# Hybrid conformer and pooling block on eight cores: layer norm two steps sooner, own PSUM banks for the map outputs, split first loads, seven more weight tiles in bf16 halves

## The chip, the cores and the metric

One Trainium2 chip, all 8 cores. Each core computes 128 of the 1024 tokens and streams all weights for itself; the cores exchange nothing. The metric is the device time of one execution in microseconds, that of the slowest core.

## The reference

One layer, D_MODEL 1024, D_FF 2816, float32:

```python
h = rmsnorm(x, norm_mix)
val, gate, pool_in, gate_a, gate_b = split(h @ w_in + b_in)       # 5 x 1024 columns
u = causal_dwconv(val * sigmoid(gate), taps=31)
ya = silu(layernorm(u)) @ conv_w_out
yb = grouped_maps(trailing_means(pool_in, 2/4/8/16) - pool_in) * scale
x = x + (sigmoid(gate_a) * ya + sigmoid(gate_b) * yb) @ mix_w_out
a, g = split(causal_dwconv(rmsnorm(x, norm_ffn) @ w_up, taps=3))
x = x + (gelu(a) * g) @ w_down
out = rmsnorm(x, norm_final)
```

## The kernel before

Channels lie on the partitions, tokens on the free axis (160 with the conv's halo, 130 from the pooling on, 128 at the end). The weights are one stream of 124 tiles of 128 x 1024 float32 (512 KB), in the order in which TensorE uses them. That order, `GROUPS`, is also the loop of every engine: g0, v0, g1, v1 ... (gate and value), b0..b7 (gate_b), p0..p7 (pool input), a0..a6 (gate_a), w0, w1 (the grouped maps), a7, o0..o7 (conv_w_out), x0..x7 (mix_w_out), and then triples u, u, d (two up tiles and the down tile of three pairs earlier), which end in d19, d20, d21. A step is an index n of this list; at step n each engine does, in program order, what its loop holds for n, and an engine that waits holds back all that is behind it.

**Native and split tiles.** A native tile is multiplied in float32 as it lies in `raw` (18 slots, filled by SyncE's queue, a slot is asked for again once its tile is used up). A split tile is first cut into two bf16 halves: ScalarE copies the high half to `w_hi` (`high_half`, L323), VectorE writes the remainder to `w_lo` (L497), both rings of 13; TensorE then does three bf16 products (L751 to L753) instead of one float32 product (L748; for down tiles L761 to L763 instead of L765). `HI_STEP` and `LO_STEP` say at which step each engine makes a half. The data side of a split product is also in halves: h (h_hi, h_lo), z, mg, and for down tiles `pr_hi` (ScalarE, L469) and `pr_lo` (GpSimd, L731), which have `PR` = 2 places. In the down tiles d0 to d21, those in `NATIVE_DOWNS` (0, 2, 4, 6, 7, 8, 10, 12, 13, 14, 16, 18) are native, the ten others split.

**ScalarE's loop in the last stage** is short and sets the order of its work at step n: the high halves for n; if n is an up tile, wait for TensorE to finish it and write its first tap (L454); if n-1 closed a pair, gelu (L460); if n-2 closed pair p and d_p is split, wait for the product of the pair (GpSimd, L724) and make `pr_hi`:

```python
i = SPLIT_DOWNS.index(p)
act.wait_ge(prod_done, p + 1)
if i >= PR:
    act.wait_ge(group_done, AT["d", SPLIT_DOWNS[i - PR]] + 1)
```

VectorE's loop there is: the low halves for n, then the two other taps of up tile n (L626).

**The middle.** The layer norm of the conv branch takes its mean ahead of p0 and its variance ahead of p5 (two products on TensorE, L740), the root at p5 (L332, with a table load), the reciprocal and the scaling on VectorE at p5 (L491, L553), silu at p6, p7, a0 (L369). z is cut into halves by ScalarE (L377) and VectorE (L565). The map outputs of w0, w1 are read from PSUM by VectorE in two batches of four (`yb`, L559), the first behind the low halves of step w1, the second behind those of step a7. Outputs take PSUM banks 0 to 5 in turn, so w3 shares a bank with o0 and o0 waits for the second batch. In the o tiles VectorE merges each output (L590, L592), in the x tiles it adds the residual (L580).

**The start.** x comes in two DMAs, then tile 0 and the rest. TensorE multiplies constants 13 times, adds up the squares of the first half of x, does the first half of g0, adds up the second half of the squares, and goes on with g0 and v0 on data not yet normalised.

Of the kernel before, what the change touches and what calls it, by code (L numbers as in the profile page):

```python
# [62 lines left out]

NATIVE_DOWNS = [c for c in range(FT - 2) if c % 2 == 0 or c in (7, 13)]
NATIVE = [AT[kind, c] for kind in "bp" for c in range(KT)] + [AT["x", c] for c in range(KT // 2)] + [AT["a", 0], AT["a", 1], AT["u", 5]] + [AT["d", c] for c in NATIVE_DOWNS]
SPLIT = [n for n, (kind, c) in enumerate(GROUPS) if kind in "bpaoxud" and n not in NATIVE]
# [11 lines left out]

WARM = 13
STAT_LAG = 2  # L80
# [49 lines left out]
for _kind, _c in GROUPS[:MIX_FROM]:  # L130
    OUTS += [("w", 2 * _c), ("w", 2 * _c + 1)] if _kind == "w" else [(_kind, _c)]
BANK_OF = {o: i % 6 for i, o in enumerate(OUTS)}
UP_BANKS = (0, 1, 2, 3, 6, 7)
for _kind, _c in GROUPS[MIX_FROM:]:
    if _kind in "oxu":
        OUTS.append((_kind, _c))

        BANK_OF[_kind, _c] = UP_BANKS[_c % len(UP_BANKS)] if _kind == "u" else _c % 4
DOWN_BANK, STAT_BANK, VAR_BANK = 4, 7, 6
# [11 lines left out]
def build(nc, x, par_in, gain_in, stream, out):  # L151
# [9 lines left out]
    with ctx:  # L161
# [6 lines left out]
        def sems(*names):  # L168
            return [sem(n) for n in names]
# [76 lines left out]
        def over_tiles(t, k):  # L246
            return t.unsqueeze(1).broadcast_to([P, k, t.shape[-1]])

        par_loaded, gain_loaded, out_stored, root_ready = sems(
            "par_loaded", "gain_loaded", "out_stored", "root_ready")  # L250
# [10 lines left out]
        sga_done, sgb_done, yb_done = sems("sga_done", "sgb_done", "yb_done")  # L261
        ln_mean, ln_d, ln_sqd, ln_var, ln_std, ln_inv, ln_n, z_done, z_hi_done, z_lo_done = sems(
            "ln_mean", "ln_d", "ln_sqd", "ln_var", "ln_std", "ln_inv", "ln_n", "z_done", "z_hi_done", "z_lo_done")
        down_bank_done = sem("down_bank_done")
# [27 lines left out]
        @block.sync  # L292
        def _(sp):
            for i, (k0, k1) in enumerate(HALVES):
                a = HEAD + k0 * T if i else 0
                sp.dma_start(head_t[:, a:HEAD + k1 * T], x[:, a:HEAD + k1 * T]).then_inc(x_loaded[i], 16)

            for n in range(NGROUPS):
# [8 lines left out]
                sp.dma_start(raw_of(n), stream[n * P:(n + 1) * P, :]).then_inc(raw_loaded[n % RAW], 16)  # L307
                if n == 2:
                    sp.dma_start(par[:, :], par_in).then_inc(par_loaded, 16)
            for h, done in ((1, res_v), (0, res_a)):  # L310

                sp.wait_ge(done, 1)
                sp.dma_start(out[:, h * BANK:(h + 1) * BANK], half(res, h)).then_inc(out_stored, 16)
            sp.wait_ge(out_stored, 16 * DOWN_BANKS)

        @block.scalar
        def _(act):
# [36 lines left out]

            for n, (kind, c) in enumerate(GROUPS[:MIX_FROM]):
                if n == SQUARE_AT:
# [13 lines left out]
                if n + 1 in Z_AT:  # L370

                    k0, k1 = QUARTERS[Z_AT.index(n + 1)]
                    if k0 == 0:

                        act.wait_ge(group_done, AT["a", 1] + 1)
                    act.wait_ge(z_done, k1)
                    act.activation(z_hi[:, k0:k1, :], z[:, k0:k1, :], ACT.Copy).then_inc(z_hi_done, 1)  # L377
# [110 lines left out]
        def _(vec):  # L488
# [28 lines left out]

            for n, (kind, c) in enumerate(GROUPS[:MIX_FROM]):
                if n in POOLED_AT:
                    g = POOLED_AT.index(n)  # L520
# [21 lines left out]
                if n == DIFF_AT:  # L542

                    vec.wait_ge(ln_mean, 1)
                    for k0, k1 in HALVES:
                        vec.tensor_tensor(acc[:, k0:k1, :], acc[:, k0:k1, :], over_tiles(bank(STAT_BANK, 0, N), k1 - k0),
                                          ALU.subtract).then_inc(ln_d, 1)
                if n == INV_AT:

                    invert(N, ln_std, ln_inv)  # L550
                    vec.wait_ge(ln_inv, 1)
                    for k0, k1 in HALVES:
                        vec.tensor_tensor(acc[:, k0:k1, :], acc[:, k0:k1, :], over_tiles(rstd[:, 0:N], k1 - k0), ALU.mult).then_inc(ln_n, 1)  # L553
                if n in YB_AT:

                    for m in range(*HALVES[YB_AT.index(n)]):
                        vec.wait_ge(group_done, AT["w", m // (KT // 2)] + 1)
                        vec.wait_ge(sgb_done, m + 1)
                        vec.scalar_tensor_tensor(sgb[:, m, :], place(("w", m // 2), N, m % 2 * N), par1("scale", m),  # L559
                                                 sgb[:, m, :], ALU.mult, ALU.mult).then_inc(yb_done, 1)  # L560
                if n in Z_AT:
# [80 lines left out]
        def _(pool):  # L642
# [35 lines left out]
            for n, (kind, c) in enumerate(GROUPS[:MIX_FROM]):  # L678
# [56 lines left out]
        def _(pe):  # L735
# [64 lines left out]
            for n, (kind, c) in enumerate(GROUPS[:MIX_FROM]):  # L800
# [35 lines left out]
            for n in range(MIX_FROM, FFN_FROM):  # L836
# [106 lines left out]
```

## Time and profile before

| | |
|---|---|
| median of 3 runs (range) | 231.34 us (231.17 to 231.85) |
| the profiled execution: its own time | 233.63 us |
| its span on the slowest core, core 2 | 231.8 us |
| spans of cores 0 to 7 | 229.0, 226.9, 231.8, 228.1, 228.8, 226.3, 229.4, 228.3 us |
| mean granted TensorE clock, lowest and highest core | 0.980 (core 2), 1.000 (core 5) |

The time of an execution is the span of its slowest core and 1.8 us around it. The profiled execution is 2.3 us above the median of the others.

### The profile page before, as it was taken

The numbers are of one execution on the slowest core, as the hardware profiler recorded it, in microseconds if no ns is written. First come the engines' busy times: TensorE is split into PE (matmuls) and PEld (weight loads), VectorE is DVE, ScalarE is ACT, GpSimd is POOL, SyncE is SP. The second block draws the span as 40 slices with busy tenths as digits, with TensorE's granted clock in tenths as the row PEclk, the third lists the DMA queues.
The fourth block names the chain that finished last, engine by engine and source line by source line (L and its number), as shares of the span: only waits on it lengthen the run. The fifth ranks groups of instructions, "written<-read, shape, count | busy, mean of one in ns | idle before, by whom it ended". The sixth has DMA issues, their size and how long they took to land.

```text
span 231.8 us, 5848 instructions; the slowest of 8 cores (226.3 to 231.8 us)
## 1 busy us (share of the span) xinstructions
PE 215.6 (93%) x2304; PEld 191.6 (83%) x2304; DVE 186.7 (81%) x267; ACT 167.5 (72%) x354; POOL 101.7 (44%) x81
## 2 busy tenths in 40 slices
PE   8779999999999999299999999999999999999990
PEld 8679999999999999299998898688678777767740
DVE  0379999998706979935899889999998997899972
ACT  5177989988248999417568698779687785787773
POOL 0018999999039940003366006541444224333330
PEclk9999999999999999869999999999999999999997
DMA  6899999999999999999999979999999999990002
GB/s 138 295 314 346 336 333 340 348 309 310 339 329 356 316 356 336 298 312 318 353 317 327 345 250 284 305 339 332 348 336 349 336 296 304 317 358 23 3 0 90
DMA packets 18746, 67.45 MB, mean 291 GB/s; under 512 B 2080, under 2 KB 2080, under 8 KB 18720
## 3 DMA queue, kind: packets, MB, share of 16 engines
q1 hardware_dynamic: 18720, 67.09, 87.7%
q8 instruction: 18, 0.29, 0.5%
q14 instruction: 8, 0.07, 0.2%
HBM read 66.56 MB, written 0.52 MB: 289 GB/s over the span
## 4 chain that ended last, share of the span: by engine, by line
PE 46%; DVE 28%; DMA 13%; ACT 9%; issue 2%; SPq 1%; DVEq 0%; ACTq 0%
PE ps L748 20%; DVE w_lo L497 18%; DMA raw<-in_stream 13%; PE ps L751 7%; PE ps L752 6%; PE ps L753 6%; PE ps L765 5%; DVE shared L626 5%; ACT w_hi L323 2%; ACT shared L369 1%; PE ps L761 1%; PE ps L763 1%; PE ps L762 1%; ACT shared L454 1%; DVE shared L582 1%
## 5 line engine op out<-in xcount | busy, mean ns | idle before, releaser
L497 DVE TENSOR_TENSOR w_lo<-raw,w_hi 128x1024 bf16<-128x1024 f32 x71 | 88.4, 1260 | 8.1 <-ACT w_hi L323 8.0
L323 ACT ACTIVATE w_hi<-raw 128x1024 bf16<-128x1024 f32 x71 | 74.2, 1047 | 4.1 <-DMA raw<-in_stream 4.0
L751 PE MATMUL ps<-h_lo,w_hi 128*128 128x130 bf16 x368 | 64.2, 220 | 2.2 <-DVE w_lo L497 1.2
L748 PE MATMUL ps<-xg,raw 128*128 128x160 f32 (+2 forms) x512 | 64.7, 289 | 0.0
L748 PEld LDWEIGHTS ps<-xg,raw 128*128 128x128 f32 x512 | 64.4, 190 | 0.0
L753 PE MATMUL ps<-h_hi,w_lo 128*128 128x130 bf16 x368 | 64.1, 219 | 0.0
L752 PE MATMUL ps<-h_hi,w_hi 128*128 128x130 bf16 x368 | 64.1, 219 | 0.0
L724 POOL TENSOR_TENSOR shared<-shared 128x128 f32<-128x128 f32 x22 | 26.4, 1202 | 57.8 <-DVE shared L626 29.8
L686 POOL TENSOR_TENSOR shared<-glu,par 128x2470 f32<-128x2470 f32 x8 | 38.1, 4816 | 17.2 <-DVE glu L531 17.2
L751 PEld LDWEIGHTS ps<-h_lo,w_hi 128*128 128x128 bf16 x368 | 35.8, 97 | 9.0 <-DVE w_lo L497 5.3
L752 PEld LDWEIGHTS ps<-h_hi,w_hi 128*128 128x128 bf16 x368 | 35.9, 98 | 3.8 <-issue 3.6
L541 DVE TENSOR_REDUCE acc<-shared 128x130 f32<-128x4030 f32 x8 | 34.8, 4349 | 1.6 <-POOL shared L686 1.6
L408 ACT ACTIVATE shared<-glu,par 128x130 f32<-128x130 f32 x96 | 32.7, 514 | 4.1 <-DVE glu L531 3.9
L753 PEld LDWEIGHTS ps<-h_hi,w_lo 128*128 128x128 bf16 x368 | 35.6, 97 | 0.0
L626 DVE SCALAR_TENSOR_TENSOR shared<-ps,par,shared 128x128 f32<-128x128 f32 x82 | 28.3, 348 | 6.2 <-ACT shared L454 4.8
L454 ACT ACTIVATE shared<-ps,par 128x128 f32<-128x128 f32 x41 | 18.4, 451 | 12.2 <-PE ps L753 12.2
L765 PE MATMUL ps<-raw,shared 128*128 128x512 f32 x48 | 23.2, 606 | 0.0
L751 PE MATMUL ps<-xg,w_hi 128*128 128x130 bf16 x88 | 17.3, 237 | 4.3 <-issue 4.3
L752 PE MATMUL ps<-xg,w_hi 128*128 128x130 bf16 x88 | 17.3, 236 | 0.0
L753 PE MATMUL ps<-xg,w_lo 128*128 128x130 bf16 x88 | 17.3, 236 | 0.0
L707 POOL TENSOR_TENSOR shared<-shared 128x130 bf16<-128x130 f32 x8 | 4.6, 574 | 24.8 <-ACT shared L423 24.8
L751 PEld LDWEIGHTS ps<-xg,w_hi 128*128 128x128 bf16 x88 | 9.4, 107 | 4.4 <-issue 4.4
(114 smaller groups left out, 280.7 us busy)
## 6 DMA issues: line engine op xcount, KB each, us to landing
raw<-in_stream SPq DMA_DIRECT2D x124, 512.0 KB, 15.2
glu<-in_gain SPq DMA_DIRECT2D x1, 512.0 KB, 15.2
out<-sg SPq DMA_DIRECT2D x2, 256.0 KB, 2.2
head<-in_x SPq DMA_DIRECT2D x1, 352.0 KB, 3.4
par<-in_par SPq DMA_DIRECT2D x1, 328.0 KB, 12.5
head<-in_x SPq DMA_DIRECT2D x1, 320.0 KB, 5.6
```

The costliest lines, as they stand in the source:

```text
L323: act.activation(half_of(w_hi, n), raw_of(n), ACT.Copy).then_inc(hi_done, 1)
L408: act.activation(conv[m % CONV_BUFS][:, :, k], glu[:, m, k:k + N], ACT.Identity, bias=par1("conv_b", m) if k == 0 else 0.0, scale=par1("co ...
L497: vec.tensor_tensor(half_of(w_lo, m), raw_of(m), half_of(w_hi, m), ALU.subtract).then_inc(lo_done, 1)
L541: vec.tensor_reduce(acc[:, m, :], conv[m % CONV_BUFS], mybir.AxisListType.X, ALU.add).then_inc(added, 1)
L626: vec.scalar_tensor_tensor(up_conv[:, c % (2 * FR), :], u[:, k:k + OWN], par1("ffn_w", f * FTAPS + k), up_conv[:, c % (2 * FR), :], ALU.mu ...
L686: pool.tensor_tensor(conv[c % CONV_BUFS][:, :, ACT_TAPS:TAPS].rearrange("p n k -> p k n"), windows(glu[:, c, ACT_TAPS:ACT_TAPS + N], POOL_ ...
L724: pool.tensor_tensor(prod[:, p % FR, :], up_conv[:, (c - 1) % (2 * FR), :], up_conv[:, c % (2 * FR), :], ALU.mult).then_inc(prod_done, 1)
L748: return nc.tensor.matmul(dst, raw_of(n)[:, j * P:(j + 1) * P], x[0], start=start, stop=stop, skip_group_check=shared)
L751: nc.tensor.matmul(dst, hi, x_lo, start=start, stop=False, skip_group_check=shared)
L752: nc.tensor.matmul(dst, hi, x_hi, start=False, stop=False, skip_group_check=shared)
L753: return nc.tensor.matmul(dst, lo, x_hi, start=False, stop=stop, skip_group_check=shared)
L765: mm = nc.tensor.matmul(down_acc(h), x[0], half(raw_of(n), h), start=False, stop=c == FT - 1, skip_group_check=True)
```

## The change

It touches five places.

- Start: x half 0, half of tile 0, x half 1, other half of tile 0, each in its own DMA; g0 begins on the first half of its weights. VectorE squares the second half of x in two pieces; 10 constant products instead of 13; ScalarE's queue issues a DMA of 64 pieces of 64 bytes out of the first eight tiles into a buffer that nothing reads.
- Layer norm: mean ahead of p1, variance ahead of p3 (four products, and one GpSimd addition fewer), a root's table load by itself at p0, root, reciprocal and scaling at p3, silu at p4 to p6. VectorE does the mean, the scaling and yb of a step ahead of its low halves.
- Banks: w0..w3 take banks 4 to 7, a tiles and o, x tiles the banks 0 to 3 from 2 on.
- a0, a1, x2, x3 become split tiles, and `HI_FIRST` sets the steps of the high halves of the a tiles, of x2..x7 and u0..u4; the low half is due one step later. x2 is high at o0, x3 and x4 at o1, x5 at o2, x6 at o3, x7 at o4 (before, x4 to x7 were at o4 to o7).
- d14, d16, d18 become split tiles, so that all down tiles from d14 on are split.

```diff
-NATIVE_DOWNS = [c for c in range(FT - 2) if c % 2 == 0 or c in (7, 13)]
-NATIVE = ... + [AT["x", c] for c in range(KT // 2)] + [AT["a", 0], AT["a", 1], AT["u", 5]] + ...
+MIX_NATIVE = 2
+NATIVE_DOWNS = [c for c in range(14) if c % 2 == 0 or c in (7, 13)]
+NATIVE = ... + [AT["x", c] for c in range(MIX_NATIVE)] + [AT["u", 5]] + ...
-WARM = 13
+WARM = 10
-MEAN_BEFORE = AT["p", 0]
+MEAN_BEFORE = AT["p", 1]
+ROOT_AT = AT["p", 0]
-VAR_BEFORE = AT["p", 5]
-STD_AT = AT["p", 5]
-INV_AT = AT["p", 5]
-SWISH_AT = [AT["p", 6], AT["p", 7], AT["a", 0]]
+VAR_BEFORE = AT["p", 3]
+STD_AT = AT["p", 3]
+INV_AT = AT["p", 3]
+SWISH_AT = [AT["p", 4], AT["p", 5], AT["p", 6]]
+HI_FIRST = {("a", 0): ("p", 2), ("a", 1): ("p", 3), ("a", 2): ("p", 4), ("a", 3): ("p", 5), ("a", 4): ("p", 6), ("a", 5): ("p", 7), ("a", 6): ("p", 7), ("a", 7): ("a", 0),
+            ("x", 2): ("o", 0), ("x", 3): ("o", 1), ("x", 4): ("o", 1), ("x", 5): ("o", 2), ("x", 6): ("o", 3), ("x", 7): ("o", 4),
+            ("u", 0): ("o", 7), ("u", 1): ("x", 0), ("u", 2): ("x", 1), ("u", 3): ("x", 2), ("u", 4): ("x", 3)}
...
+    if GROUPS[_g] in HI_FIRST:
+        _hi = AT[HI_FIRST[GROUPS[_g]]]
+        _lo = _hi + 1
...
-BANK_OF = {o: i % 6 for i, o in enumerate(OUTS)}
+BANK_OF = {o: {"w": 4 + o[1], "a": (o[1] + 2) % 4}.get(o[0], i % 6) for i, o in enumerate(OUTS)}
...
                 sp.dma_start(head_t[:, a:HEAD + k1 * T], x[:, a:HEAD + k1 * T]).then_inc(x_loaded[i], 16)
+                done = first_loaded if i == 0 else raw_loaded[0]
+                sp.dma_start(raw[:, k0 * P:k1 * P], stream[0:P, k0 * P:k1 * P]).then_inc(done, 16)
...
+            act.dma_start(first_rows[:, :], stream[0:8 * P:16, 0:16]).then_inc(rows_read, 16)
...
-                    after(pool.tensor_tensor(ln_sq[:, 0:4, :], ln_sq[:, 0:4, :], ln_sq[:, 4:8, :], ALU.add))
-                    pool.tensor_tensor(ln_sq[:, 0:2, :], ln_sq[:, 0:2, :], ln_sq[:, 2:4, :], ALU.add).then_inc(sq_summed, 1)
+                    pool.tensor_tensor(ln_sq[:, 0:4, :], ln_sq[:, 0:4, :], ln_sq[:, 4:8, :], ALU.add).then_inc(sq_summed, 1)
...
-                    output_tile(n, (kind, c), (mg_hi, mg_lo), 0, (lambda k: (mg_lo_done, k + 1)) if c == KT // 2 else None)
+                    output_tile(n, (kind, c), (mg_hi, mg_lo), 0, (lambda k: (mg_lo_done, k + 1)) if c == MIX_NATIVE else None)
```

## Rows read from the trace of the kernel before

**Rows 1.** The page: busy time by engine, and DMA's busy tenths in 40 slices.
```profile
PE 215.6 (93%) x2304; PEld 191.6 (83%) x2304; DVE 186.7 (81%) x267; ACT 167.5 (72%) x354; POOL 101.7 (44%) x81
...
DMA  6899999999999999999999979999999999990002
```

**Rows 2.** Waits, whole span: engine and line, for whom, us in total, times, longest.
```profile
PE ps L751 <- issue: 4.3, 1, 4.3
...
ACT w_hi L323 <- DMA raw<-in_stream: 4.0, 2, 3.3
```

**Rows 3.** Timeline of TensorE, core 2, v0: start us, us, operation, idle before.
```profile
13.19 2.44 PE L748 MATMUL ps<-sg,raw 128*128 128x160 f32 x16 [1.34 <-DMA raw<-in_stream]
```

**Rows 4.** Timeline of TensorE, core 1, the mean ahead of p0.
```profile
59.95 0.49 PE L740 MATMUL ps<-acc,mean_w 128*128 128x130 f32 x2 [0.60 <-DVE acc L541]
```

**Rows 5.** Timeline of TensorE, core 2: variance, maps, first o tile.
```profile
71.06 0.61 PE L740 MATMUL ps<-shared,mean_w 128*128 128x130 f32 x4
...
87.84 4.17 PE L748 MATMUL ps<-pooled,raw 128*128 128x130 f32 x32
...
97.96 0.27 PE L751 MATMUL ps<-xg,w_hi 128*128 128x130 bf16 x1 [4.29 <-issue]
```

**Rows 6.** Windows of TensorE, core 2: stretch, length, busy, clock, DMA share, GB/s.
```profile
92.10:93.50 1.40, 1.36 (x24) 1.00 1.06 354
97.90:100.70 2.80, 2.74 (x26) 0.50 0.94 316
```

**Rows 7.** Window of core 1, its stand at the first o tile; busy of five engines.
```profile
93.00:98.00 5.00, 2.59 (x46) 2.62 (x47) 4.18 (x10) 0.31 (x1) 0.00 (x0) 1.00 1.01 279
```

**Rows 8.** Timeline of VectorE, core 2, from the layer norm to x7.
```profile
76.88 1.99 DVE L553 TENSOR_TENSOR acc<-acc,rstd 128x520 f32<-128x520 f32 x2
...
94.55 1.13 DVE L559 SCALAR_TENSOR_TENSOR sg<-ps,par,sg 128x130 f32<-128x130 f32 x4
...
110.94 1.22 DVE L497 TENSOR_TENSOR w_lo<-raw,w_hi 128x1024 bf16<-128x1024 f32 x1
112.08 0.28 DVE L590 TENSOR_TENSOR shared<-ps,sg 128x130 f32<-128x130 f32 x1
...
113.30 0.29 DVE L580 TENSOR_TENSOR shared<-ps,head 128x130 f32<-128x130 f32 x1 [0.61 <-PE ps L748]
...
126.51 0.29 DVE L580 TENSOR_TENSOR shared<-ps,head 128x130 f32<-128x130 f32 x1
```

**Rows 9.** Groups by line: the residual's products: busy us, mean ns, idle before.
```profile
L833 PE MATMUL ps<-par,shared 128*128 128x128 f32 x16 | 3.4, 294 | 0.5 <-DVE shared L580 0.5
```

**Rows 10.** Timeline of VectorE, core 2, the last triples.
```profile
204.15 2.61 DVE L497 TENSOR_TENSOR w_lo<-raw,w_hi 128x1024 bf16<-128x1024 f32 x2
...
210.67 0.74 DVE L626 SCALAR_TENSOR_TENSOR shared<-ps,par,shared 128x128 f32<-128x128 f32 x2 [0.34 <-ACT shared L454]
...
213.10 2.61 DVE L497 TENSOR_TENSOR w_lo<-raw,w_hi 128x1024 bf16<-128x1024 f32 x2
...
222.08 2.61 DVE L497 TENSOR_TENSOR w_lo<-raw,w_hi 128x1024 bf16<-128x1024 f32 x2
```

**Rows 11.** Timeline of ScalarE, core 2, the end.
```profile
219.62 0.31 ACT L469 ACTIVATE pr_hi<-shared 128x128 bf16<-128x128 f32 x1
219.83 1.04 ACT L323 ACTIVATE w_hi<-raw 128x1024 bf16<-128x1024 f32 x1
220.90 0.46 ACT L454 ACTIVATE shared<-ps,par 128x128 f32<-128x128 f32 x1
...
224.03 0.31 ACT L469 ACTIVATE pr_hi<-shared 128x128 bf16<-128x128 f32 x1 [1.52 <-PE ps L763]
...
226.61 0.60 ACT L477 ACTIVATE shared<-ps 128x512 f32<-128x512 f32 x1
```

**Rows 12.** The chain that ended last, down tiles: start us, us, what.
```profile
220.87 1.77 PE ps L765 x4
```

**Rows 13.** Timeline of GpSimd, core 2, the last pair.
```profile
222.58 1.02 POOL L724 TENSOR_TENSOR shared<-shared 128x128 f32<-128x128 f32 x1 [2.15 <-ACT shared L460]
```

More of the change, by code:

```diff
@@ L60 @@
 MIX_FROM, FFN_FROM = AT["o", 0], AT["u", 0]
-NATIVE_DOWNS = [c for c in range(FT - 2) if c % 2 == 0 or c in (7, 13)]
-NATIVE = [AT[kind, c] for kind in "bp" for c in range(KT)] + [AT["x", c] for c in range(KT // 2)] + [AT["a", 0], AT["a", 1], AT["u", 5]] + [AT["d", c] for c in NATIVE_DOWNS]
+MIX_NATIVE = 2
+NATIVE_DOWNS = [c for c in range(14) if c % 2 == 0 or c in (7, 13)]
+NATIVE = [AT[kind, c] for kind in "bp" for c in range(KT)] + [AT["x", c] for c in range(MIX_NATIVE)] + [AT["u", 5]] + [AT["d", c] for c in NATIVE_DOWNS]
 SPLIT = [n for n, (kind, c) in enumerate(GROUPS) if kind in "bpaoxud" and n not in NATIVE]
@@ L136 @@
         OUTS.append((_kind, _c))
-        BANK_OF[_kind, _c] = UP_BANKS[_c % len(UP_BANKS)] if _kind == "u" else _c % 4
+        BANK_OF[_kind, _c] = UP_BANKS[_c % len(UP_BANKS)] if _kind == "u" else (_c + 2) % 4
 DOWN_BANK, STAT_BANK, VAR_BANK = 4, 7, 6
@@ L247, in over_tiles @@
             return t.unsqueeze(1).broadcast_to([P, k, t.shape[-1]])
-        par_loaded, gain_loaded, out_stored, root_ready = sems(
-            "par_loaded", "gain_loaded", "out_stored", "root_ready")
+        par_loaded, gain_loaded, out_stored, root_ready, first_loaded = sems(
+            "par_loaded", "gain_loaded", "out_stored", "root_ready", "first_loaded")
         x_loaded = [sem(f"x_loaded{i}") for i in range(len(HALVES))]
@@ L261, in build @@
         sga_done, sgb_done, yb_done = sems("sga_done", "sgb_done", "yb_done")
-        ln_mean, ln_d, ln_sqd, ln_var, ln_std, ln_inv, ln_n, z_done, z_hi_done, z_lo_done = sems(
-            "ln_mean", "ln_d", "ln_sqd", "ln_var", "ln_std", "ln_inv", "ln_n", "z_done", "z_hi_done", "z_lo_done")
+        ln_mean, ln_root, ln_d, ln_sqd, ln_var, ln_std, ln_inv, ln_n, z_done, z_hi_done, z_lo_done = sems(
+            "ln_mean", "ln_root", "ln_d", "ln_sqd", "ln_var", "ln_std", "ln_inv", "ln_n", "z_done", "z_hi_done", "z_lo_done")
         down_bank_done = sem("down_bank_done")
@@ L296, in _ @@
                 sp.dma_start(head_t[:, a:HEAD + k1 * T], x[:, a:HEAD + k1 * T]).then_inc(x_loaded[i], 16)
-            for n in range(NGROUPS):
+                done = first_loaded if i == 0 else raw_loaded[0]
+                sp.dma_start(raw[:, k0 * P:k1 * P], stream[0:P, k0 * P:k1 * P]).then_inc(done, 16)
+            for n in range(1, NGROUPS):
                 m = n - RAW
@@ L307, in _ @@
                 sp.dma_start(raw_of(n), stream[n * P:(n + 1) * P, :]).then_inc(raw_loaded[n % RAW], 16)
+                if n == 8:
+                    sp.wait_ge(rows_read, 16)
                 if n == 2:
@@ L355, in _ @@
             for n, (kind, c) in enumerate(GROUPS[:MIX_FROM]):
+                if n == ROOT_AT:
+                    act.activation(std[:, 0:1], eps[:, :], ACT.Sqrt).then_inc(ln_root, 1)
                 if n == SQUARE_AT:
@@ L361, in _ @@
                 if n == STD_AT:
+                    act.wait_ge(ln_root, 1)
                     deviation(N, VAR_BANK, ln_var, ln_std)
@@ L373, in _ @@
                     if k0 == 0:
-                        act.wait_ge(group_done, AT["a", 1] + 1)
+                        act.wait_ge(group_done, AT["p", 7] + 1)
                     act.wait_ge(z_done, k1)
@@ L502, in _ @@
             vec.wait_ge(x_loaded[1], 16)
-            vec.tensor_tensor(sq[:, k0:k1, :], xs[:, k0:k1, :], xs[:, k0:k1, :], ALU.mult).then_inc(sq_v, 1)
+            for q0, q1 in QUARTERS[2:]:
+                vec.tensor_tensor(sq[:, q0:q1, :], xs[:, q0:q1, :], xs[:, q0:q1, :], ALU.mult).then_inc(sq_v, 1)
             for k in range(k0, k1):
@@ L518, in _ @@
             for n, (kind, c) in enumerate(GROUPS[:MIX_FROM]):
+                if n == DIFF_AT:
+                    vec.wait_ge(ln_mean, 1)
+                    for k0, k1 in HALVES:
+                        vec.tensor_tensor(acc[:, k0:k1, :], acc[:, k0:k1, :], over_tiles(bank(STAT_BANK, 0, N), k1 - k0),
+                                          ALU.subtract).then_inc(ln_d, 1)
+                if n == INV_AT:
+                    invert(N, ln_std, ln_inv)
+                    vec.wait_ge(ln_inv, 1)
+                    for k0, k1 in HALVES:
+                        vec.tensor_tensor(acc[:, k0:k1, :], acc[:, k0:k1, :], over_tiles(rstd[:, 0:N], k1 - k0), ALU.mult).then_inc(ln_n, 1)
+                if n in YB_AT:
+                    for m in range(*HALVES[YB_AT.index(n)]):
+                        vec.wait_ge(group_done, AT["w", m // (KT // 2)] + 1)
+                        vec.wait_ge(sgb_done, m + 1)
+                        vec.scalar_tensor_tensor(sgb[:, m, :], place(("w", m // 2), N, m % 2 * N), par1("scale", m),
+                                                 sgb[:, m, :], ALU.mult, ALU.mult).then_inc(yb_done, 1)
                 if n in POOLED_AT:
@@ L541, in _ @@
                         vec.tensor_reduce(acc[:, m, :], conv[m % CONV_BUFS], mybir.AxisListType.X, ALU.add).then_inc(added, 1)
[L542 to L560, printed above, removed]
                 if n in Z_AT:
@@ L804, in _ @@
                 elif n == VAR_BEFORE:
-                    mean(bank(VAR_BANK, 0, N), [(ln_sq[:, k, :], (sq_summed, 1)) for k in range(2)], ln_var)
-                weights_ready(n)
+                    mean(bank(VAR_BANK, 0, N), [(ln_sq[:, k, :], (sq_summed, 1)) for k in range(4)], ln_var)
+                if n == 0:
+                    pe.wait_ge(first_loaded, 16)
+                else:
+                    weights_ready(n)
                 if kind != "w":
@@ L812, in _, with halfway @@
                     if n == 0:
+                        def halfway():
+                            mean(bank(STAT_BANK, 0, T), [(sq[:, k, :], (sq_v, (k - KT // 2) // 2 + 1)) for k in range(KT // 2, KT)], n1_mean, False)
+                            weights_ready(0)
                         output_tile(n, (kind, c), [xu], a, lambda k: (x_gained_a, k + 1) if k < KT // 2 else (x_gained, k - KT // 2 + 1),
-                                    lambda: mean(bank(STAT_BANK, 0, T), [(sq[:, k, :], (sq_v, 1)) for k in range(KT // 2, KT)], n1_mean, False))
+                                    halfway)
                         continue
@@ L821, in _ @@
                 for q in (2 * c, 2 * c + 1):
-                    pe.wait_ge(*evicted(before_in_bank((kind, q))))
+                    before = before_in_bank((kind, q))
+                    if before:
+                        pe.wait_ge(*evicted(before))
+                    else:
+                        pe.wait_ge(ln_std, 1)
+                        pe.wait_ge(ln_d, len(HALVES))
                     pe.wait_ge(pooled_done, q + 1)
```

1 line of the change is left out of this document (added).

## The prediction

> **What bounds the kernel now.** I read the page first: TensorE is busy for 93% of the span, VectorE 81%, ScalarE 72%, and the DMA engines nearly all the way to the last tenth [rows 1]. So neither share names the bound, and I went on to the waits. ScalarE, the first to touch a split tile's weights, waited for the stream twice only [rows 2]: DMA is busy because it runs ahead, and an engine that gets faster meets it later, not at once. The timelines then show three regimes. In the first 90 us TensorE runs almost without a gap. At the first o tile it stands for 4.29 us [rows 5]; the second batch of yb, which frees o0's bank, stands on VectorE behind the low halves of the steps before (first batch at 94.55 [rows 8]; one low half and the second batch follow, to about 97.9). Then TensorE runs on at half clock: 24 products, one tile, fit in 1.36 us at clock 1.00, and 26 records fill 2.74 us at 0.50, the lower level of 1.2 GHz [rows 6]. In the u, u, d triples VectorE binds: two triples, one with a split and one with a native down tile, take 8.95 us from 204.15 to 213.10 and 8.98 us from there to 222.08, with 0.34 us of idle shown between [rows 10]. TensorE needs 4 x 1.36 us for the up tiles, 1.77 us for the native down tile [rows 12] and some 1.3 us for the split one: 8.5 us.
>
> **The start.** The same bytes come before tile 1, so v0 on core 2, which waited 1.34 us for it to 13.19 [rows 3], gains nothing. A core whose tile 1 is in time can have g0 done about 1 us sooner: the first half of g0 waits for half a tile. The tiny DMA costs nothing I can see (nobody reads its buffer); bounds 0 and 1.3 us of gain. On such a core the mean ahead of p0 also waited for the last conv sum, 0.60 us [rows 4]; a step later that wait goes.
>
> **Layer norm.** The variance comes two p steps sooner and has two products more (0.4 us): on core 2 at 67.3 instead of 71.06 [rows 5], since the mean only changes places with p0. The table load stands at p0, where ScalarE has time. So root, reciprocal and scaling follow directly: the scaling ends near 71.6 instead of 78.9 [rows 8]. This alone moves no product of TensorE: it buys VectorE seven microseconds to begin its low halves in.
>
> **The middle.** The banks take away the wait for yb (4.29 us) and with it the fall of the clock; a0, a1 save 0.4 us each (1.8 against 1.36). That would be up to 8 us. But VectorE now has a longer list ahead of the last merge. From 71.6: 22 low halves (a0 to a7, o0 to o7, x2 to x7; before, x6 and x7 came after the last merge and a0, a1, x2, x3 not at all) at 1.14 (110.94 to 112.08 [rows 8]) are 25.1 us, two yb batches at 1.13 are 2.3, eight merges at 0.6 are 4.8, the z halves and pooled steps (eight at about 0.36, estimated from the same kind of operation) 2.9: 35.1 us, end 106.7. ScalarE's high halves come in the same stretch, some of them just in time, and those of x4 to x7 are asked for three to five groups sooner and may meet the stream: I add 2 us, bounds 0 and 5. The last merge is near 108.7, so x0 is done at 109.0, 4.0 us sooner than before (just ahead of 113.30 [rows 8]). From there to the last x tile: x1 1.8 and six split tiles at 1.36 and 0.28 for the residual's product (16 records in 3.4 us [rows 9], partly hidden) are 11.6 us, and VectorE, which has no low half left at x5 to x7, follows at once; before it was 13.2 us (113.30 to 126.51 [rows 8]). Gain 1.6 us. Middle: 5.6 us on core 2, bounds 1.5 and 8.5. All that follows in the FFN keeps its pace and its shift: VectorE and TensorE bind there, and the stream is ahead.
>
> **The down tiles.** The plain price first: each of d14, d16, d18 saves TensorE 0.45 us and costs VectorE 1.3 (2.61 for two [rows 10]), ScalarE 0.95 + 0.2, GpSimd 0.5. VectorE's part of a triple is then 2.54 + 0.64 + 1.14 + 0.65 = 4.97 us against 4.48. But I count the wait it adds as well. `pr_hi` of pair p waits until the split down tile two places back in `SPLIT_DOWNS` is done, as `PR` is 2. Before, that was long past (for 19 it was d15). Now from d14 on every down tile is split, so the pair p waits for d_(p-2), and by the loop's order ScalarE comes to this wait at the first up tile of a triple, while d_(p-2) is the *end* of the same triple. ScalarE stands there until TensorE has done the second up tile and the down tile. Queued behind: the next high half, the first tap of the second up tile, gelu, the high half of the next down tile. For them wait VectorE's taps, behind these (in order) the low halves of the next triple's second up tile and down tile, and for those TensorE. That makes a ring from one down tile to the next: down tile done, 0.1; `pr_hi` 0.21 (219.62 to 219.83 [rows 11]); high half 0.95; tap to VectorE's start 0.49 (as 220.90 and the taps behind it); taps 0.65 (0.74 with their overlap [rows 10]); two low halves 2.61 [rows 10]; start 0.06; down tile 1.3: 6.35 us. The other path, through the up tile (low half 1.22, up tile 1.36, down tile 1.3), is equally long. Before, a triple took 4.48 us. Rings: d14 to d15, to d16, to d17, to d18, 4 x 1.87 = 7.5 us. Behind d18 the pair 20 holds ScalarE in the same way: `pr_hi`, high half of d20, tap, high half of d21, gelu (0.1 + 0.2 + 0.95 + 0.35 + 1.0 + 0.3 = 2.9), product on GpSimd 1.02 [rows 13], `pr_hi` 0.3, `pr_lo` 0.6, a start of 0.3, down tile 1.3: 6.4 us, against 226.61 - 222.64 = 4.0 us [rows 11, 12]: 2.4 us. d14 itself ends 0.5 us sooner. Sum of the tail: 7.5 + 2.4 - 0.5 = +9.4 us. The trace has this wait once, where three split down tiles follow each other at the end: ScalarE stood 1.52 us for d19 before the last `pr_hi` [rows 11]. Bounds: below, VectorE's mere extra work with all waits hidden, 3 x 1.3 less 1.4 saved by TensorE, +2; above, +12 if the high halves too come one step late.
>
> **Sum.** Core 2's span: 231.8 - 0 - 5.6 + 9.4 = 235.6, and with 1.8 around it 237.4 us. This execution stands 2.3 us above the median of 231.34; core 2 lost most by the clock and by its late tile 1. A core such as core 1 (226.9) did not lose the clock, gains 1 + 0.6 at the start and only some 1.3 in the middle, where VectorE's list now ends soon after it did: 226.9 - 2.9 + 9.4 = 233.4. Core 0 (229.0), in between, 234.3. The slowest core of a usual execution should be near 234.2, time 236.0 us, 2% slower.
>
> **The rivals.**
> - *Ring as above, middle gains 3 to 6* (chance 0.62): 236.0, own range 233.5 to 238.5.
> - *The ring costs little* (0.12), the other side: the wait for `pr` is over before ScalarE's queue matters, because the second up tile and the down tile are quick. It decides at the point where the four rings and the end cost less than the middle's 4.5 us: a ring under 5.3 us. Then 231.3 - 4.5 + 2 = 229. Against it: the ring's durations are each a row, and nothing in it overlaps.
> - *The clock falls in the tail* (0.13). In each ring TensorE works 4.0 of 6.35 us, with one gap of some 2 us. Before the fall at the o tiles it stood for 4.29 us [rows 5, 6]; on core 1, whose TensorE worked 2.59 of 5 us at the same place, the clock stayed at 1.00, its upper level of 2.4 GHz [rows 7]. So 2 us should not do it, but it comes five times. Where it falls, up tile and down tile take up to twice their 2.65 us: two falls, +4, 240; five, +10 at most.
> - *The middle gives nothing back* (0.10): high halves of x4 to x7 wait for the stream, the merges queue behind their low halves: gain 1, time 239.
> - Rest, small effects that cancel, within 0.3% (0.03).
>
> The Trainium skill, TensorE: Matmul & The Clock Gate, "HAM oscillation — how this bites in real kernels", describes a loop in which every wait throttles TensorE again, so that each round starts at half clock; by that rule the third case would be the likely one, and each of the five rounds would cost up to 2.65 us. The rows here bear it out for one long wait and not for the shorter one.
>
> **How the numbers follow.** Likeliest 236.0. With the third and fourth case inside, the range is 232 to 240.5; the second case and the far end of the third stay out. A change of under 0.3% (0.7 us) can't be told from none here. Faster 0.12, same 0.03, slower 0.85.
>
> **What would show it.** Right: an idle of 2 us or more ahead of ScalarE's `pr_hi` (L469), put down to TensorE's last down product, five times from about 200 us on; down tiles some 6.3 us apart; no gap at the first o tile and clock 1.00 there; x0 done near 109 on a core like core 2, VectorE without idle before it. Wrong: triples of 5 us or less at the end, or a gap that has moved to x0 or x2.

## The result, and the profile after

The changed kernel takes 238.33 us, median of 9 runs (237.87 to 240.67); the kernel before, beside it, 231.45 us, median of 10 (230.72 to 231.85). It is 6.9 us slower by the medians; by the means, which the ratio goes by, 7.3 (ratio 1.031, 95% interval 1.028 to 1.034). Some executions run at a granted clock of 0.8 to 0.93 on some or all of their cores and take longer, whatever the kernel, so only executions of one kind are compared below, and where cores 4 to 7 alone lost their clock, a kernel is measured by the slowest of cores 0 to 3. The profiled execution took 238.12 us, 235.9 us of it the span of core 7; the other cores have 234.9 to 235.6 us.

The page of the kernel after, busy time by engine and the granted clock in 40 slices, against [rows 1]:

```profile
PE 213.6 (91%) x2340; PEld 187.9 (80%) x2340; DVE 195.8 (83%) x275; ACT 174.5 (74%) x365; POOL 104.4 (44%) x83
...
PEclk9999999999999999999999999999999999999999
```

VectorE has 9.1 us more to do, ScalarE 7.0, TensorE 2.0 less. The clock row has a 9 in each slice: the fall at the first o tile is gone and none has come at the end. Next the waits of core 7, whole span (engine and line, for whom, us in total, times, longest); before, the first of them had one stand, of 1.52 us [rows 11]:

```profile
ACT pr_hi L487 <- PE ps L781: 12.2, 5, 2.5
DVE shared L645 <- ACT shared L472: 11.2, 12, 1.5
...
ACT w_hi L336 <- DMA raw<-in_stream: 3.1, 5, 1.2
```

ScalarE stands five times for TensorE's last down product (L781), and behind it VectorE's taps stand for ScalarE's. The timeline of ScalarE on core 7 shows where, against [rows 11] (start us, us, operation, idle before):

```profile
197.77 0.31 ACT L487 ACTIVATE pr_hi<-shared 128x128 bf16<-128x128 f32 x1 [2.25 <-PE ps L781]
...
204.29 0.31 ACT L487 ACTIVATE pr_hi<-shared 128x128 bf16<-128x128 f32 x1 [2.48 <-PE ps L781]
...
210.82 0.31 ACT L487 ACTIVATE pr_hi<-shared 128x128 bf16<-128x128 f32 x1 [2.48 <-PE ps L781]
...
217.34 0.31 ACT L487 ACTIVATE pr_hi<-shared 128x128 bf16<-128x128 f32 x1 [2.48 <-PE ps L781]
217.56 1.04 ACT L336 ACTIVATE w_hi<-raw 128x1024 bf16<-128x1024 f32 x1
218.51 0.44 ACT L472 ACTIVATE shared<-ps,par 128x128 f32<-128x128 f32 x1
...
223.87 0.31 ACT L487 ACTIVATE pr_hi<-shared 128x128 bf16<-128x128 f32 x1 [2.48 <-PE ps L781]
...
227.72 0.31 ACT L487 ACTIVATE pr_hi<-shared 128x128 bf16<-128x128 f32 x1 [1.10 <-POOL shared L742]
...
230.69 0.60 ACT L495 ACTIVATE shared<-ps 128x512 f32<-128x512 f32 x1
```

The first five `pr_hi` are those of pairs 16 to 20, let go by the ends of d14 to d18: 6.52 us from one to the next, where a triple took 4.48 to 4.68. VectorE's timeline on the same core, one such round, against [rows 10] (`x2` is two operations in a row):

```profile
216.29 1.22 DVE L515 TENSOR_TENSOR w_lo<-raw,w_hi 128x1024 bf16<-128x1024 f32 x1
218.98 0.74 DVE L645 SCALAR_TENSOR_TENSOR shared<-ps,par,shared 128x128 f32<-128x128 f32 x2 [1.48 <-ACT shared L472]
219.64 2.61 DVE L515 TENSOR_TENSOR w_lo<-raw,w_hi 128x1024 bf16<-128x1024 f32 x2
222.17 0.72 DVE L645 SCALAR_TENSOR_TENSOR shared<-ps,par,shared 128x128 f32<-128x128 f32 x2
```

It stands 1.48 us at the first taps. TensorE's timeline, core 7, from the end of d15, two rounds earlier, has the two stands that a round has there:

```profile
203.82 0.38 PE L781 MATMUL ps<-w_lo,pr_hi 128*128 128x512 bf16 x1
204.51 0.23 PE L769 MATMUL ps<-h_lo,w_hi 128*128 128x130 bf16 x1 [0.31 <-DVE w_lo L515]
...
207.86 0.23 PE L769 MATMUL ps<-h_lo,w_hi 128*128 128x130 bf16 x1 [1.81 <-DVE w_lo L515]
```

Reading one round across the three engines, from the end of d17 at 217.26: `pr_hi` 217.34, high half 217.56, tap 218.51, VectorE's taps 218.98, its two low halves 219.64 to 222.25, down tile, next `pr_hi` 223.87. No engine works all through it; each hands on to the next.

Windows of core 7: stretch, length, busy of TensorE, its weight load, VectorE, ScalarE, GpSimd, then clock, DMA share, GB/s. The first is the place of [rows 7], the second the rest of the o tiles, the third four rounds at the end:

```profile
93.00:98.00 5.00, 5.00 (x93) 5.00 (x90) 4.93 (x11) 2.45 (x3) 0.00 (x0) 1.00 0.95 286
98.00:103.00 5.00, 3.57 (x64) 3.42 (x62) 4.93 (x8) 4.12 (x7) 3.33 (x3) 1.00 1.01 341
197.70:223.80 26.10, 17.60 (x216) 12.91 (x216) 19.84 (x29) 16.18 (x28) 5.69 (x8) 1.00 0.34 119
```

At the first o tile TensorE no longer stands. In the next five microseconds it works 3.57 of 5: it stands 1.43 us ahead of o6, for VectorE's merge (L609), and VectorE is busy in both windows. VectorE's timeline of the same stretch, against [rows 8]:

```profile
67.45 0.97 DVE L509 RECIPROCAL rstd<-std 128x130 f32<-128x130 f32 x1 [4.03 <-ACT std L345]
68.45 1.45 DVE L549 TENSOR_TENSOR acc<-acc,rstd 128x520 f32<-128x520 f32 x2
69.83 4.42 DVE L515 TENSOR_TENSOR w_lo<-raw,w_hi 128x1024 bf16<-128x1024 f32 x3
...
93.17 1.14 DVE L555 SCALAR_TENSOR_TENSOR sg<-ps,par,sg 128x130 f32<-128x130 f32 x4
...
107.86 0.29 DVE L611 TENSOR_TENSOR shared<-shared,sg 128x130 f32<-128x130 f32 x1
108.74 0.29 DVE L599 TENSOR_TENSOR shared<-ps,head 128x130 f32<-128x130 f32 x1 [0.58 <-PE ps L766]
```

Between 67.45 and the last merge at 107.86 it is idle for 0.32 and 0.40 us only. x0 is done at 108.7.

Where it went, from the times at which TensorE finished a tile, in us. Core 1 kept its clock before; core 2 was the slowest then [rows 5], and core 7 is the slowest now:

```
tile      before            after
       core 1  core 2   core 1  core 2  core 7
g0       11.8    11.9     10.5    10.8    10.5
g2       20.5    22.2     20.2    19.8    21.0
b7       58.7    60.4     58.4    58.0    59.2
p7       76.8    77.6     76.0    75.7    76.9
o0       96.9   100.7     92.9    92.5    93.7
x0      108.3   113.3    107.9   107.5   108.7
x7      120.4   125.4    119.2   118.8   120.2
u0      124.3   129.3    122.4   122.0   123.2
d13     194.9   199.8    192.8   192.4   193.7
d21     221.6   226.6    229.8   229.4   230.7
```

Up to d13 the change gains 6.1 us from the slowest core to the slowest, 7.4 on core 2 and 2.1 on core 1. From d13 to d21 it takes 37.0 us on every core, where it took 26.7: +10.2.

### The profile page after: what moved, and what is told of

The parts are those of the page before. It is cut to its first block, busy times and chain, and to the rows that moved or that the text cites. A ratio compares the mean times of both kernels' runs of the same rounds, so it can differ in the third digit from the quotient of the medians.

```text
span 235.9 us, 5956 instructions; the slowest of 8 cores (234.9 to 235.9 us)
## 1 busy us (share of the span) xinstructions
PE 213.6 (91%) x2340; PEld 187.9 (80%) x2340; DVE 195.8 (83%) x275; ACT 174.5 (74%) x365; POOL 104.4 (44%) x83
## 4 chain that ended last, share of the span: by engine, by line
PE 50%; DVE 27%; ACT 8%; DMA 5%; issue 4%; SPq 2%; POOLq 0%; POOL 0%; ACTq 0%; DVEq 0%
PE ps L766 24%; DVE w_lo L515 17%; PE ps L769 6%; DMA raw<-in_stream 5%; PE ps L770 5%; PE ps L771 5%; PE ps L783 5%; DVE shared L645 4%; ACT w_hi L336 2%; PE ps L779 1%; PE ps L781 1%; PE ps L780 1%; ACT shared L472 1%; ACT shared L387 1%; SPq L318 1%
## 5 line engine op out<-in xcount | busy, mean ns | idle before, releaser
L515 DVE TENSOR_TENSOR w_lo<-raw,w_hi 128x1024 bf16<-128x1024 f32 x78 | 98.3, 1281 | 1.0 <-ACT w_hi L336 1.0
L336 ACT ACTIVATE w_hi<-raw 128x1024 bf16<-128x1024 f32 x78 | 81.5, 1048 | 3.1 <-DMA raw<-in_stream 3.1
L769 PE MATMUL ps<-h_lo,w_hi 128*128 128x130 bf16 x384 | 67.2, 220 | 10.1 <-DVE w_lo L515 9.4
L766 PE MATMUL ps<-xg,raw 128*128 128x160 f32 (+2 forms) x480 | 61.6, 290 | 0.7 <-DMA raw<-in_stream 0.6
L766 PEld LDWEIGHTS ps<-xg,raw 128*128 128x128 f32 x480 | 60.8, 190 | 1.1 <-DMA raw<-in_stream 1.1
L472 ACT ACTIVATE shared<-ps,par 128x128 f32<-128x128 f32 x41 | 18.3, 450 | 7.0 <-PE ps L771 7.0
L749 POOL TENSOR_TENSOR pr_lo<-shared,pr_hi 128x128 bf16<-128x128 f32 x13 | 9.3, 715 | 20.0 <-ACT pr_hi L487 20.0
L783 PE MATMUL ps<-raw,shared 128*128 128x512 f32 x36 | 17.4, 606 | 0.0
L487 ACT ACTIVATE pr_hi<-shared 128x128 bf16<-128x128 f32 x13 | 4.0, 309 | 17.7 <-PE ps L781 12.2
L725 POOL TENSOR_TENSOR shared<-shared 128x130 bf16<-128x130 f32 x8 | 7.7, 962 | 20.2 <-ACT shared L441 20.2
L769 PE MATMUL ps<-xg,w_hi 128*128 128x130 bf16 x88 | 15.2, 220 | 1.6 <-DVE shared L609 1.4
## 6 DMA issues: line engine op xcount, KB each, us to landing
glu<-in_gain SPq DMA_DIRECT2D x1, 512.0 KB, 12.5
```

Of the source, the lines that this page charges most:

```text
L336: act.activation(half_of(w_hi, n), raw_of(n), ACT.Copy).then_inc(hi_done, 1)
L515: vec.tensor_tensor(half_of(w_lo, m), raw_of(m), half_of(w_hi, m), ALU.subtract).then_inc(lo_done, 1)
L766: return nc.tensor.matmul(dst, raw_of(n)[:, j * P:(j + 1) * P], x[0], start=start, stop=stop, skip_group_check=shared)
L769: nc.tensor.matmul(dst, hi, x_lo, start=start, stop=False, skip_group_check=shared)
L783: mm = nc.tensor.matmul(down_acc(h), x[0], half(raw_of(n), h), start=False, stop=c == FT - 1, skip_group_check=True)
```

## The experiments

My theory was the prediction's: ScalarE's wait for the place of `pr_hi` makes the end slower, the banks make the middle faster. The rivals were that the end is slow by VectorE's added low halves, whatever the places, and that the middle's gain isn't the banks'.

**Three places for `pr` in the changed kernel.** The added low halves stay and the wait goes.

```diff
-PR = 2
+PR = 3
```

> The changed kernel with PR = 3 places for pr_hi and pr_lo, nothing else. Theory (ring over the two places): pair p then waits for the down tile three pairs back, which is done by then; ScalarE's idle ahead of pr_hi goes, triples at the end fall from 6.5 us to about 5.0 us (VectorE's 4.97 us of work), the end comes 6.5 to 8 us sooner: about 231, ratio to before 0.99 to 1.00. Rival (the extra low halves of d14, d16, d18 on VectorE are the cost, not the wait): nothing much changes, 236 or more, triples stay above 6 us.

Measured 230.58 us (230.22 to 230.99), ratio to before 0.996 (0.994 to 0.997): 7.8 us under the changed kernel. ScalarE's timeline of its core 0:

```profile
205.01 0.31 ACT L487 ACTIVATE pr_hi<-shared 128x128 bf16<-128x128 f32 x1
...
209.97 0.31 ACT L487 ACTIVATE pr_hi<-shared 128x128 bf16<-128x128 f32 x1
...
214.92 0.31 ACT L487 ACTIVATE pr_hi<-shared 128x128 bf16<-128x128 f32 x1
...
219.87 0.31 ACT L487 ACTIVATE pr_hi<-shared 128x128 bf16<-128x128 f32 x1 [2.07 <-POOL shared L742]
```

No stand for TensorE is left, and a triple takes 4.95 us. From d13 to d21 all eight cores take 29.1 us, where the changed kernel takes 37.0 and the kernel before 26.7. So the wait is 7.9 of the 10.2 us by the traces, 7.8 by the times; a changed number of places, with not one operation fewer, undoes it.

**The down tiles as before, the rest as changed.**

```diff
-NATIVE_DOWNS = [c for c in range(14) if c % 2 == 0 or c in (7, 13)]
+NATIVE_DOWNS = [c for c in range(FT - 2) if c % 2 == 0 or c in (7, 13)]
```

> The changed kernel with the down tiles as before (d14, d16, d18 native). Theory: the whole tail cost goes (10.2 us by the trace), leaving the gain of start and middle: about 228, ratio 0.98 to 0.99. Rival (the middle gave nothing and the loss lies elsewhere too): 231 or more.

Measured 228.32 us (228.18 to 228.5), ratio 0.986 (0.985 to 0.988): 10.0 us under the changed kernel. All that stands ahead of the down tiles is together worth 3.2 us (ratio 0.986 of 231.6).

**The down tiles alone, in the kernel before.** The same line the other way round.

```diff
-NATIVE_DOWNS = [c for c in range(FT - 2) if c % 2 == 0 or c in (7, 13)]
+NATIVE_DOWNS = [c for c in range(14) if c % 2 == 0 or c in (7, 13)]
```

> The kernel before with d14, d16, d18 split and nothing else. Theory: the ring alone, +9.5 to +10.5 us: about 241.5, ratio 1.04 to 1.045. Rival (the ring hurts only with the other changes, whose shift brings the stream close): 234 or less.

Measured 242.03 us (241.71 to 242.91), ratio 1.046 (1.043 to 1.049): +10.4 us. ScalarE's timeline on its core 2 has the same step of 6.52 us:

```profile
208.26 0.31 ACT L469 ACTIVATE pr_hi<-shared 128x128 bf16<-128x128 f32 x1 [2.48 <-PE ps L763]
...
214.78 0.31 ACT L469 ACTIVATE pr_hi<-shared 128x128 bf16<-128x128 f32 x1 [2.48 <-PE ps L763]
```

From d13 to d21 it too takes 37.0 us on every core. So the two parts of the change add: the down tiles cost 10.4 by themselves, 10.0 inside the change.

**The down tiles alone, with three places.** Both lines above, in the kernel before.

```diff
-PR = 2
+PR = 3
-NATIVE_DOWNS = [c for c in range(FT - 2) if c % 2 == 0 or c in (7, 13)]
+NATIVE_DOWNS = [c for c in range(14) if c % 2 == 0 or c in (7, 13)]
```

> The kernel before with d14, d16, d18 split and PR = 3. Theory: what stays is VectorE's plain load, 3 x 1.3 us less some idle and TensorE's saving: +1.5 to +3 us, about 233.5. Rival (halving more down tiles is a gain once the wait is gone): 231 or less.

Measured 234.38 us (233.56 to 234.59), ratio 1.013 (1.011 to 1.014): +2.75 us is what remains without the wait (29.1 us from d13 to d21, +2.4). VectorE's timeline on its core 2 gives the pace, 4.96 us from one pair of low halves to the next, with no idle between them:

```profile
206.56 2.61 DVE L497 TENSOR_TENSOR w_lo<-raw,w_hi 128x1024 bf16<-128x1024 f32 x2
209.10 0.72 DVE L626 SCALAR_TENSOR_TENSOR shared<-ps,par,shared 128x128 f32<-128x128 f32 x2
209.74 1.22 DVE L497 TENSOR_TENSOR w_lo<-raw,w_hi 128x1024 bf16<-128x1024 f32 x1
210.87 0.73 DVE L626 SCALAR_TENSOR_TENSOR shared<-ps,par,shared 128x128 f32<-128x128 f32 x2
211.52 2.61 DVE L497 TENSOR_TENSOR w_lo<-raw,w_hi 128x1024 bf16<-128x1024 f32 x2
```

The rival thus has a true part, a quarter of the loss: with or without the wait these three tiles don't pay, as VectorE was full there already.

**The banks alone, in the kernel before.** The a tiles and w0 to w3 in their new banks, the o and x tiles from bank 2 on, and the wait of the w tiles that goes with it.

```diff
-BANK_OF = {o: i % 6 for i, o in enumerate(OUTS)}
+BANK_OF = {o: {"w": 4 + o[1], "a": (o[1] + 2) % 4}.get(o[0], i % 6) for i, o in enumerate(OUTS)}
...
-        BANK_OF[_kind, _c] = UP_BANKS[_c % len(UP_BANKS)] if _kind == "u" else _c % 4
+        BANK_OF[_kind, _c] = UP_BANKS[_c % len(UP_BANKS)] if _kind == "u" else (_c + 2) % 4
...
-                    pe.wait_ge(*evicted(before_in_bank((kind, q))))
+                    before = before_in_bank((kind, q))
+                    if before:
+                        pe.wait_ge(*evicted(before))
+                    else:
+                        pe.wait_ge(ln_std, 1)
+                        pe.wait_ge(ln_d, len(HALVES))
```

> The kernel before with the new banks for the a, w, o and x outputs and nothing else. Theory (the wait of o0 for yb and the clock lost behind it are nearly all that the middle had to give; the earlier layer norm only makes room for more low halves): no gap at o0, x0 done some 3 to 5 us sooner, about 227.5, as fast as the changed kernel with the old down tiles (228.3) or faster. Rival (the earlier layer norm and the split a0, a1, x2, x3 carry their part of the gain): 229.5 to 230.5.

By the slowest of cores 0 to 3, before: 229.6 us (median of 9 runs, 228.5 to 230.0); banks alone: 224.5 (7 runs, 224.0 to 225.3). That is -5.1 us. All of the change but its down tiles gives -4.2 by the same measure (225.4, its four runs 225.1 to 225.9, taken at another time, with 229.6 before then too). A window of its core 1, at the place of [rows 7]:

```profile
93.00:98.00 5.00, 5.00 (x90) 4.88 (x87) 4.86 (x14) 0.53 (x2) 0.35 (x1) 1.00 0.99 296
```

And x0 in VectorE's timeline of the same core:

```profile
105.40 0.29 DVE L580 TENSOR_TENSOR shared<-ps,head 128x130 f32<-128x130 f32 x1 [0.68 <-PE ps L748]
```

TensorE works all through, and x0 is done at 105.4; on the same core of the changed kernel it was done at 107.9.

**x tiles as before.** The kernel with the old down tiles, and x2, x3 native again, with the high halves of x and u where they were.

```diff
-MIX_NATIVE = 2
+MIX_NATIVE = 4
...
-            ("x", 2): ("o", 0), ("x", 3): ("o", 1), ("x", 4): ("o", 1), ("x", 5): ("o", 2), ("x", 6): ("o", 3), ("x", 7): ("o", 4),
-            ("u", 0): ("o", 7), ("u", 1): ("x", 0), ("u", 2): ("x", 1), ("u", 3): ("x", 2), ("u", 4): ("x", 3)}
+            }
```

> The changed kernel with the old down tiles, x2 and x3 native again and the steps of the halves of x4 to x7 and u0 to u4 by the old rule. Theory (VectorE's list ahead of the last merge is the bound of the middle): the gap of 1.4 us at o6 goes, x0 is done about 3 us sooner than the 108 of the old-down-tiles run, 1.5 to 2 us of it are paid back by the x tiles: 227 against 228.3. Rival (the early halves of x and u pay): 229 or more.

Measured: 225.28 and 226.30 us in the two runs with all cores at their full clock, spans of 222.4 to 223.1 us in the profiled one; by cores 0 to 3 223.4 us (8 runs, 222.9 to 224.1), -6.2 against before. This is the fastest version of the study, about 2.5 us under the one with the old down tiles and 12.5 under the changed kernel. VectorE's timeline on its core 3:

```profile
104.32 0.29 DVE L598 TENSOR_TENSOR shared<-ps,head 128x130 f32<-128x130 f32 x1 [0.58 <-PE ps L765]
```

x0 at 104.3 instead of 107.7 (the kernel with the old down tiles, core 3). Six low halves of x2 to x7 no longer stand on VectorE ahead of the last merge, and the last merge is what x0 waits for. The run takes back the split of x2 and x3 and the early halves of x4 to x7 and u0 to u4 all at once; it doesn't divide them.

The traces do divide what lies between this kernel and the banks alone. By the median of cores 0 to 3, p7 is done at 75.8 us here and at 76.7 there, and from p7 to x0 the two take 28.4 and 28.5 us. So their whole difference of about 1 us is there before a0 begins, in the start and the mean's step; the split of a0 and a1 and the earlier scaling gave x0 nothing in that company.

**The start as before**, and **the start without the small DMA**, each in the kernel with the old down tiles. The first has whole loads, 13 constant products and the squares in one piece; the second only this:

```diff
-                if n == 8:
-                    sp.wait_ge(rows_read, 16)
...
-            act.dma_start(first_rows[:, :], stream[0:8 * P:16, 0:16]).then_inc(rows_read, 16)
```

> The changed kernel with the old down tiles and the whole start as before. Theory (what g0 gains at the start is lost by v1 or g2, whose tiles are not there yet): 0 to 0.5 us slower than 228.3. Rival (the start term of the forecast, 1 us of gain): 229.3.

> The changed kernel with the old down tiles and without the DMA of 64 small pieces. Theory: no difference, 228.3. Rival (the small reads bring something of the stream sooner, tile 1 came at 10.3 to 10.8 us in the changed kernel and as late as 13.1 before): 0.5 to 2 us slower, and a late tile 1 on some core.

By the slowest of cores 0 to 3: start as before 225.7 us (9 runs, 225.1 to 226.1), no small DMA 225.3 (8 runs, 224.5 to 225.5; one run with all cores at full clock took 227.83, where the kernel with it took 228.18 to 228.5). Between these two the new start, less the small DMA, is worth 0.4 us, within the spread of either; against the kernel with the whole new start (225.4) it is 0.3. The small DMA is worth nothing that these runs can tell.

**Banks, x as before, x and start as before, once more**, timed against each other.

> The banks alone once more, for a comparison of whole chips. The cores of one die had spans of 223.4 to 225.2 us against 226.4 to 230.0 of the kernel before in the last call. Theory (the banks carry the middle's gain): about 227, ratio 0.98. Rival: above 229.

> Once more the changed kernel with old down tiles, x2 and x3 native and the old steps for the halves of x4 to x7 and u0 to u4. Theory (the early halves of x and u fill VectorE ahead of the last merge and cost 2 to 3 us): about 225.5, ratio 0.975, faster than the old-down-tiles run at 0.986. Rival: as that run, 228.

> As the run before, and the start too as before. Theory (the stream takes back what g0 gains): within 0.5 us of that run. Rival (the start is worth 1 us): 226.5 against 225.5.

With all eight cores at a clock of about 0.88, the kernel before takes 250.69 us. Ratios to it: banks alone 0.986 (0.984 to 0.989), x as before 0.982 (0.980 to 0.985), x and start as before 0.985 (0.983 to 0.987). The order is the one found above, but the intervals overlap, so these runs don't establish it: the medians of the last two differ by 0.3 us, and that of the banks alone lies 0.9 us above that of x as before.

**x as before, a third time**, for a time at full clock.

> The same kernel as in the second and the last call (old down tiles, x2 and x3 native, old steps for the halves of x4 to x7 and u0 to u4), for its time where the cores run at full clock: 225.5, ratio to before 0.975. If the early halves of x and u cost nothing: 228, as the run with the old down tiles alone.

It was not had: 244.34 against 248.94 us, cores 0 to 3 at a clock of 0.92 to 0.94, the others at 0.87 to 0.90. The kernel is the faster one there too; its time at full clock rests on the two runs above, so the tenths of its gain stay open.

## Why the prediction was right or wrong, by its steps

It said 236.0 us, 232 to 240.5, by the first case; the time was 238.33. Step by step:

- **The ring of the down tiles held, slightly short.** Forecast 6.35 us a round (its terms as written add up to 6.37), measured 6.52. The stations of the round above are those of the sum; `pr_hi` to high half 0.22, high half to tap 0.95, tap to VectorE 0.47, taps 0.66, two low halves 2.61. The term that was mis-sized is the down tile: 1.3 was its six products at their pace, but ScalarE is let go by the end of the last one, 1.47 us after the first began (202.73 to 204.20: 203.82 and 0.38 in the row). That the wait makes the ring and not the added work is shown by the two kernels with three places.
- **The tail in all** was forecast at +9.4 and came to +10.2, and +10.0 and +10.4 by the two kernels that differ in the down tiles alone. The four rounds cost 7.8 for a forecast of 7.5: they took 26.1 us, and before 18.3, not four times 4.48, since two of these triples took 4.68. The end behind d18 was put at 6.4 us and took 6.9 (223.8 to 230.7), +2.9 for +2.4: the `pr_lo` of the last pair took 0.95 us on GpSimd where 0.6 was taken, the down tile again 0.17 more. d14 was 0.5 us sooner, as forecast.
- **The bound of the plain work**, +2, was +2.75 (three places, down tiles alone); 4.97 us for VectorE's part of a triple was 4.95.
- **The gap and the clock at the first o tile went** as forecast. The experiment with the banks alone shows that they did it: no layer norm moved, no tile split.
- **VectorE's list ahead of x0** has the 22 low halves that were counted. On core 7 it took 38.3 us (69.8 to 108.2) instead of 35.1. By the starts of its rows the first eight low halves took 11.0 us where 9.1 was taken, the z and pooled steps 3.7 instead of 2.9, the merges 4.4 instead of 4.8, one small operation (L595) that was not in the list 0.3, and the 2 us allowed for halves that come late were 0.7. On core 2, of which the forecast spoke, x0 came at 107.5 for a forecast of 109.0. It gained 5.8 us there for 4.0: 1.9 us were there at p7, mostly because core 2 did not stand for tile 1 in this execution (1.34 us before), and 3.9 came from p7 to x0. That core 7's 108.7 is so near 109.0 is luck in part.
- **The x tiles** gave what they were said to: VectorE's x7 stands 11.5 us behind its x0 on core 7, 11.3 on cores 1 and 2, where 11.6 was forecast and 13.2 had been taken.
- **The start and the fast core's share failed in part.** On a core such as core 1 the sum gave 1 us to the start, 0.6 to the mean and 1.3 to the middle, 2.9 together. g0 did come 1.3 us sooner, but at g2 and b7 only 0.3 was left, as the weights of the next tiles came no sooner; at p7, with the mean's wait gone, it was 0.8 for 1.6. From p7 to d13 the core gained the 1.3 of the forecast: it lost 0.4 up to x0, as the list of low halves had grown, and gained 1.7 behind it. So core 1 gained 2.1 for 2.9. The runs with the old start bound that term at 0.3 to 0.4 us. The usual slowest core gained 3.2 us ahead of the down tiles, not 4.7.
- **Around the span** there are 2.2 us, where 1.8 had been carried over.

The forecast span of 234.2 stands against 235.9: 0.8 us of it is the tail. Another 0.9 stood there already at d13 (193.7, where the sum for the usual slowest core has 192.8): core 7 stood for tiles of the stream before g2, the longest times for 0.36 and 0.56 us, and was the latest core from there on. With 0.4 around the span that is the 2.1 us by which this execution lies above 236.0.

- **The rival with a cheap ring** fell. Its point was put at a round under 5.3 us; from the prediction's own terms, 4 x (round - 4.48) + 2.4 - 0.5 = 4.5, it comes out at 5.1. The round is 6.52, above either.
- **The rival of the clock** fell: over four rounds TensorE worked 17.60 of 26.10 us with gaps of 0.3 and 1.8 us, and the granted clock is 1.00, the upper level. Before, it had fallen after the gap of 4.29 us on core 2 [rows 5, 6], and the trace has more on this than the prediction used: at the same place the other seven cores stood for 3.24 to 3.26 us, and five of them (0, 3, 4, 6, 7) lost the upper level too (0.50 to 0.59 in the two microseconds from 96.0), while cores 1 and 5 stayed at 1.00. In the loop of the Trainium skill, TensorE: Matmul & The Clock Gate, "HAM oscillation — how this bites in real kernels", TensorE waits some 3 to 5 us in each round. The stands here are shorter than that, so the prediction was wrong to say that by this section the case would be the likely one. The trace agrees with the section on six cores of eight, for stands of 3.24 us or more.
- **The rival of a middle that gives nothing** fell on core 2 and, as far as x0, came true on core 1. What I hadn't as a case: that the split of x2 and x3 and the early halves of x4 to x7 and u0 to u4, together, cost about 2 us of what the banks give (2.0 by the slowest of cores 0 to 3, 225.4 against 223.4; 2.5 by the times at full clock). In the sum they stood inside VectorE's list, but never beside the list without them. By the median of cores 0 to 3, x0 is done at 105.2 with the banks alone, at 104.2 with the x tiles as before, and at 107.7 with their early halves.

Not tried: the early layer norm alone, the split of a0, a1 alone, the split of x2, x3 without the earlier halves, and three places with x as before.

## What to carry to other kernels

When more tiles use a ring of places, look where the wait for a free place stands in its engine's order and which tile frees it: here the place two tiles back was still held by the down tile of the triple that had just begun, and one more place was worth 7.8 us. With that place too, three more split tiles cost 2.75 us, as VectorE was full there already. Price a moved or added piece of work by the list of the engine that binds, with it and without it, up to the event that others wait for; work that is pulled ahead of that event delays it, though it must be done sometime anyway. And where the cores differ, sum each kind of core for itself: a gain that only the slow ones have ends where the fast ones stand.

## What the runs showed of the hardware

The granted clock stayed at 1.00 through 26.1 us in which TensorE stood again and again for up to 1.86 us, 33% of the time. In the kernel before, one stand of 3.24 to 4.29 us at the first o tile took it down on six cores, to 0.50 on core 2, and left it at 1.00 on two that had stood 3.25 and 3.26 us.

On core 1 the first tile was done 1.3 us sooner and g2, the fifth, 0.3 us, with a stand for the stream between them (0.65 us before v0).

VectorE and GpSimd were slower side by side, a cause of the slow low halves that the traces hold but no run tested. On core 7 of the kernel after, the 17 low halves (128x1024) during which GpSimd did nothing took 1.21 to 1.23 us each; the 61 others took 1.21 to 1.66, 1.30 in the mean, and the eight early ones, behind 69.8 us, lie in whole or in part beside its pooling work. GpSimd's `pr_lo` on the same core took 0.43 us while VectorE stood and 0.95 beside its low halves:

```profile
224.26 0.43 POOL L749 TENSOR_TENSOR pr_lo<-shared,pr_hi 128x128 bf16<-128x128 f32 x1 [3.09 <-ACT pr_hi L487]
...
228.11 0.95 POOL L749 TENSOR_TENSOR pr_lo<-shared,pr_hi 128x128 bf16<-128x128 f32 x1 [0.42 <-ACT pr_hi L487]
```
